# Half of a table's layout copies issued during the weight loads instead of during the first expert product

## The chip, the cores and the metric

One core of a Trainium2 chip. Engines named here: TensorE (PE; its weight loads are PEld), VectorE (DVE), ScalarE (ACT), GpSimd (POOL), and SyncE (SP), which issues nearly all DMA transfers. The core has 16 DMA engines. The metric is the device time of one execution in microseconds, lower is better.

## The reference

One inference step of a decoder layer for 512 prompt positions and 8 single-token samples (520 tokens, width 1024), all float32. First a mixing part: modulation from a condition vector, one input projection, a causal convolution of width 31 beside a state-space scan, one output projection. Then a channel part with retrieved experts, and a final norm. What matters here is the channel part, and the modulation and projections ahead of it:

```
sh1, sc1, g1, sh2, sc2, g2 = split(silu(c) @ w_ada + b_ada, 6)      # w_ada: 1024 x 6144, and 1024 x 2048 for the final norm
...
mix = concat([hc, hs]) @ w_out;  x = x + g1 * mix
h2 = modulate(rms_norm(x, norm2_g), sh2, sc2)
q = h2 @ w_q                                       # 8 heads x 2 halves x 64
s1, i1 = top_k(q1 . keys1, 16); s2, i2 = top_k(q2 . keys2, 16)
top_s, idx = top_k(s1 + s2 over all pairs, 16);  g = softmax(top_s)      # 128 experts of 16384 for each token
act = gelu(u_tab[idx] . h2);  out = sum_k g * act * v_tab[idx]      # tables u, v: 16384 x 1024
x = x + g2 * out
```

## The kernel before

**Stages.** The expert part is computed densely for most tokens: the first product multiplies the whole table u (128 tiles of 128 x 1024) with all 520 tokens, the activations are spilled to HBM, the chosen gates are built in HBM too (gate_spill), and the second product multiplies the table v (again 128 tiles) with the gated activations of the first 416 tokens (ND). The remaining 104 tokens are served row by row: their rows of v are gathered with indirect DMAs from an internal HBM tensor v_rows, in which each expert's row lies in one piece. Since the input v is stored tile by tile, v_rows is filled by 128 transfers HBM to HBM, `v_rows(n)` in the code, each of 512 KB in runs of 512 B. GpSimd starts the gathers of rows only in the second product, behind a wait for all 128 (`s_vrow`, line 643).

**The weight stream.** Ahead of the first product, 96 weight tiles go through the ring `raw` of four slots, in the order of `STREAM`: tiles 0 to 19 modulation (w_ada), 20 to 31 w_in, 32 to 43 w_ada, 44 to 47 w_glu (half size), 48 to 71 w_ada, 72 to 79 w_out, 80 to 87 w_ada, 88 to 95 w_q. A w_ada tile is used directly by TensorE in four float32 matmuls of 512 columns with 9 columns of weights (line 1403). Tiles of w_in, w_out and w_q are first split in a high and a low part by ScalarE and GpSimd (lines 671 and 553) into a ring of two, and used in 48 matmuls (line 1456); their slot in `raw` is free after the split. Between tile 63 and tile 64 TensorE computes the statistics of the convolution's norm (line 1470).

**What sets the order.** Every engine has its program written out by hand; the synchronisation is by semaphores. SP's program is one list of transfers and waits. `load(n)` waits until the tile four places before was used (`USED[n - NRAW]`) and then starts the transfer of tile n (line 437). All SP transfers go out in this order. After the stream, step m of the first product issues the next tile of table u (line 463), waits for the activation of that tile and spills it (line 484), issues v_rows transfers (9 in 8 steps, so that n = 127 goes out at step 113), then in part of the steps a gate spill (line 489).

Of the kernel before, what the change touches and what calls it, by code (L numbers as in the profile page):

```python
# [27 lines left out]
P = 128  # L28
D = 1024
KD = D // P  # L30
# [10 lines left out]
HEADS, NK, TOPK, DK = 8, 128, 16, 64  # L41
# [11 lines left out]
JB = 8  # L53
# [14 lines left out]
PRE = 120  # L68
VR0 = 6
VG = 2  # L70
HR = 2
NSMALL = 12
NMOD = 64
# [27 lines left out]
NPRE = len(STREAM)  # L101
# [12 lines left out]
def after(eng, sem, value):  # L114

    if isinstance(value, int) and value <= 0:
        return
    eng.wait_ge(sem, value)


def build(nc, dr, out):
    with ExitStack() as base:
        def sb(stack, name, shape, dt=F32):
            return stack.enter_context(nc.sbuf_tensor(name, shape, dt))

        def sem(name):
            return base.enter_context(nc.semaphore(name))
# [3 lines left out]
        vrd = nc.dram_tensor("v_rows", [P * NK, D], F32, kind="Internal").ap()  # L131
# [77 lines left out]
        with ExitStack() as tk:  # L209
            hl = sb(tk, "hl", [P, 2, 2, RAW], F32R)  # L210
            actr = sb(tk, "actr", [P, HR, T])
            selT = sb(tk, "selT", [P, 3, T])
# [32 lines left out]
            with ExitStack() as cs:  # L245
# [4 lines left out]
                sb(cs, "h2_tail", [P, 2 * KD * (T - ND) - D])  # L250
                vring = sb(cs, "v_rows_ring", [P, VG, NGT, D])
                hring = sb(cs, "hring", [P, 4, ND])
# [80 lines left out]
        s_act = sem("activation_ready")  # L333
        s_hst = [sem(f"activation_stored_{i}") for i in range(HR)]
        s_oh = sem("one_hots_ready")
# [9 lines left out]
        s_vrow = sem("v_rows_laid_out")  # L345
        s_idx = sem("row_indices_ready")
        s_ga = [sem(f"activations_gathered_{i}") for i in range(VG)]
        s_gv = [sem(f"v_rows_gathered_{i}") for i in range(VG)]
        s_wd = sem("row_weights_ready")
# [30 lines left out]
        def lows_ready(eng, n, halves):  # L380

            if n < NK + 2:
                eng.wait_ge(s_wlo, 2 * n + halves)
            else:
                eng.wait_ge(s_vlo, 2 * (n - NK - 2) + halves)
# [10 lines left out]
        def tokens_before(m):  # L396

            slots = (GATE1 - GATE0) * KD
            slot = min(slots, max(0, (m - GATE0) * KD))
            return -(-slot * ND // slots)  # L400
# [29 lines left out]
        @block.sync  # L430
        def _(sp):
            def load(n):
                kind, f = STREAM[n]
                if n >= NRAW:
                    sp.wait_ge(*USED[n - NRAW])
                w = 512 if kind == "glu" else RAW
                sp.dma_start(raw[:, n % NRAW, 0:w], dr["w_" + kind][f]).then_inc(s_raw[n % NRAW], 16)


            sp.dma_start(cT[:], dr["cT"]).then_inc(s_c, 16)  # L440
            load(0)
            for name, t in (("par", par[:]), ("bm", bm[:]), ("cm", cm[:]), ("h0", h0[:]),
                            ("cw", cw[:]), ("cvec", cvec[:]), ("bada", bada[:]), ("ngain", ngain[:])):
                sp.dma_start(t, dr[name]).then_inc(s_small, 16)
            for c in range(CT):
                sp.dma_start(stc[:, c, :, 0:CW - 1], dr["stc"][:, c]).then_inc(s_small, 16)

            load(1)
            for k in range(KD):
                sp.dma_start(x[:, k, :], dr["x"][:, k]).then_inc(s_xl, 16)  # L450
            for n in range(2, NPRE):
                load(n)
            sp.wait_ge(s_kz, 1)
            for half in range(2):
                rows = slice(DK * half, DK * half + DK)
                sp.dma_start(keys[rows, :, half, :], dr["keys"][rows]).then_inc(s_keys, 16)

            for m in range(NRAW):
                sp.wait_ge(*USED[NPRE - NRAW + m])
                sp.dma_start(raw[:, m, :], dr["u"][m]).then_inc(s_raw[m], 16)  # L460

            def peer_tile(n):
                sp.dma_start(raw[:, n % NRAW, :], dr["u"][n] if n < NK else dr["v"][n - NK])\
                    .then_inc(s_raw[n % NRAW], 16)

            def v_rows(n):

                b, q = divmod(n, KD)
                dst = vrd.rearrange("(i n) d -> i n d", n=NK)[:, b * JB:(b + 1) * JB, q * P:(q + 1) * P]
                sp.dma_start(dst, dr["v"][n].rearrange("p (j d) -> p j d", d=P)).then_inc(s_vrow, 16)  # L470

            def load_gates(b):
                sp.dma_start(GBP[b % 2][:, :, :, :].rearrange("p k j t -> p (k j t)"),
                             gpd[b].rearrange("p k n -> p (k n)")).then_inc(s_gl[b % 2], 16)

            def load_act(j):
                sp.dma_start(hring[:, j % 4, :], hd[j][:, 0:ND]).then_inc(s_hl[j % 4], 16)

            stored = 0
            for m in range(NK):  # L480
                sp.wait_ge(s_wlo, 2 * (m + 1))
                peer_tile(m + NRAW)
                sp.wait_ge(s_act, NTT + m + 1)
                sp.dma_start(hd[m], actr[:, m % HR, :]).then_inc(s_hst[m % HR], 16)
                for n in range(9 * m // 8, min(9 * (m + 1) // 8, NK)):
                    v_rows(n)
                while GBLK * (stored + 1) <= tokens_before(m):
                    sp.wait_ge(s_gev, SELC + GPB * (stored + 1))
                    sp.dma_start(gpd[:, :, stored, :].rearrange("b p n -> p b n"),
                                 stage[:, stored % 2].rearrange("p (b j) t -> p b (j t)", b=NB))\  # L490
                        .then_inc(s_gst[stored % 2], 16)
                    stored += 1
                if m == PRE:
                    for i in range(HR):
                        sp.wait_ge(s_hst[i], 16 * (m // HR))
                    for i in range(2):
                        sp.wait_ge(s_gst[i], 16 * ((NGS + 1 - i) // 2))
                    for j in range(4):
                        load_act(j)
                if m == PRE + 1:  # L500
                    load_gates(0)
                if m == PRE + 2:
                    load_gates(1)
                for j in H_AT.get(m - PRE, ()):
                    sp.wait_ge(s_w, j - 3)
                    load_act(j)
            for i in range(HR):
                sp.wait_ge(s_hst[i], 16 * NK // HR)

            for mm in range(NK):  # L510
                n = NK + mm
                if n + NRAW < 2 * NK:
                    lows_ready(sp, n, 2)
                    peer_tile(n + NRAW)
                if mm + 12 < NK:
                    sp.wait_ge(s_w, mm + JB + 1)
                    load_act(mm + 12)
                b = mm // JB
                if mm % JB == JB - 1 and b + 2 < NB:
                    sp.wait_ge(s_w, JB * (b + 2))  # L520
                    load_gates(b + 2)
            sp.wait_ge(s_hs, 3 * (KD + 1))
            for k in range(KD):
                sp.wait_ge(s_h, 2 * KD + k + 1)
                sp.dma_start(out["y"][:, k], yo[:, k, :]).then_inc(s_out, 16)
            sp.wait_ge(s_out, 16 * KD)

        @block.gpsimd
        def _(pool):
# [83 lines left out]
            def gather_acts(g):  # L613

                after(pool, s_wd, g - VG + 1)
                for c in range(NGT):
                    tok = g * NGT + c
                    pool.indirect_dma_start(ga[:, tok:tok + 1], None, hd.rearrange("n p (t o) -> (n p t) o", o=1),  # L618
                                            bass.IndirectOffsetOnAxis(ap=ida[:, tok:tok + 1], axis=0))\
                        .then_inc(s_ga[g % VG], 16)  # L620

            def gather_v(g, c):

                tok = g * NGT + c
                if c == 0:
                    after(pool, s_vd, g - VG + 1)
                pool.indirect_dma_start(vring[:, g % VG, c, :], None, vrd,  # L627
# [1117 lines left out]
```

## Time and profile before

| what | value |
|---|---|
| three executions | 2028.24, 2029.47, 2036.38 us; median 2029.47 |
| profiled execution | 2028.24 us, of it span 2026.4 us |
| TensorE busy | 1926.8 us (95%) |
| VectorE, ScalarE, GpSimd busy | 60%, 35%, 33% |
| mean granted clock of TensorE | 0.961 |
| HBM read, written | 364.78 MB, 132.35 MB |

The span is the time from the first to the last instruction on the core. The page divides it into stretches and groups; the chain of waits is followed back from the last instruction and tells which work set the end. In the rows of windows the DMA share is the mean busy share of the 16 DMA engines, and GB/s what they moved; a transfer from HBM to HBM is counted there once.

### The profile page before, as it was taken

To read this page: it belongs to the slowest core of one execution; us is meant where nothing else is said; L and a number is where in the kernel's file an instruction comes from. 1 tells how busy PE (TensorE), PEld (TensorE's weight loads), DVE (VectorE), ACT (ScalarE), POOL (GpSimd) and SP (SyncE) were. 2 spreads that over 40 slices of the span, in tenths; PEclk is the share of its full clock that TensorE was granted. 3 is DMA by queue.
4 is the path that set the end of the run, shared out by engine and by line. 5 is a ranking of instruction groups with operands and counts; after the bars stand their busy time and mean duration, and the time that the engine had idled before them with its cause. 6 is when DMAs were issued, how large, how long until landed. Compare 5 with 4: busy or idle time off the path is not lost.

```text
span 2026.4 us, 32668 instructions
## 1 busy us (share of the span) xinstructions
PE 1926.8 (95%) x12935; PEld 1735.1 (86%) x12935; DVE 1223.0 (60%) x3096; ACT 701.4 (35%) x1233; POOL 671.0 (33%) x544
## 2 busy tenths in 40 slices
PE   7988997998999999999999999999999999999996
PEld 2774662967999999999999999999889988989886
DVE  4858952230899993777667665056555655555463
ACT  1312113233333334444444444343333333333233
POOL 1541010232455554333333333453333333333300
PEclk9989579999999999999999999999999999999998
DMA  7535025241689887888788888688777777777741
GB/s 236 164 85 118 1 95 201 79 135 52 189 240 251 237 241 218 240 247 255 240 253 261 258 253 245 220 284 295 288 249 281 287 277 270 274 264 279 258 156 53
DMA packets 305111, 432.15 MB, mean 213 GB/s; under 512 B 23264, under 2 KB 225168, under 8 KB 302912
## 3 DMA queue, kind: packets, MB, share of 16 engines
q1 hardware_dynamic: 285456, 372.64, 58.1%
q0 software_dynamic: 19504, 57.44, 8.4%
q8 instruction: 102, 1.67, 0.3%
q14 instruction: 49, 0.40, 0.1%
HBM read 364.78 MB, written 132.35 MB: 245 GB/s over the span
## 4 chain that ended last, share of the span: by engine, by line
PE 87%; DMA 5%; DVE 4%; ACT 2%; issue 1%; SPq 1%; POOL 0%; DVEq 0%; ACTq 0%
PE ps L1631 36%; PE ps L1658 25%; PE ps L1456 6%; PE ps L1620 5%; PE ps L1403 4%; DMA gbp<-gate_spill 4%; PE ps L1610 2%; PE ps L1537 2%; PE ps L1535 1%; PE ps L1470 1%; PE ps L1579 1%; PE ps L1420 1%; PE ps L1552 1%; PE ps L1430 1%; DMA raw<-in_w_ada 1%
## 5 line engine op out<-in xcount | busy, mean ns | idle before, releaser
L1631 PE MATMUL ps<-h,hl 128*128 128x256 f32 (+1 forms) x6144 | 831.2, 288 | 0.0
L1631 PEld LDWEIGHTS ps<-h,hl 128*128 128x128 f32 x6144 | 764.1, 189 | 0.1
L1658 PEld LDWEIGHTS ps<-WH,hl 128*128 128x128 f32 x3072 | 575.5, 189 | 42.3 <-issue 21.8
L1658 PE MATMUL ps<-WH,hl 128*128 128x416 f32 x3072 | 593.2, 353 | 13.8 <-DVE x_res L1367 12.5
L799 ACT ACTIVATE hl<-raw 128x512 fp32r<-128x512 f32 x512 | 320.8, 629 | 734.4 <-PE ps L1631 485.1
L610 POOL TENSOR_TENSOR hl<-raw,hl 128x512 fp32r<-128x512 f32 x260 | 357.6, 1376 | 516.5 <-ACT hl L799 516.0
L1360 DVE TENSOR_TENSOR hl<-raw,hl 128x512 fp32r<-128x512 f32 x252 | 173.4, 692 | 222.0 <-ACT hl L799 222.0
L1290 DVE TENSOR_SCALAR ohA<-ps,selT 128x128 f32<-128x128 f32 x416 | 145.5, 350 | 138.7 <-PE ps L1620 127.8
L618 POOL DMA_INDIRECT gathered_act<-act_spill,act_index x104 | 103.7, 997 | 339.3 <-DVE Wd L1207 312.5
L1291 DVE TENSOR_SCALAR ohB<-ps,selT 128x128 f32<-128x128 f32 x416 | 167.3, 402 | 0.0
L1620 PE MATMUL ps<-ohB,ohA 128*128 128x128 f32 x832 | 159.5, 273 | 1.5 <-DVE ohB L1291 1.5
L852 ACT ACTIVATE WH<-wf 128x416 fp32r<-128x416 f32 x128 | 70.2, 552 | 203.1 <-DVE wf L1321 203.1
L1403 PE MATMUL ps<-raw,sil 128*9 128x512 f32 x256 | 117.2, 621 | 14.9 <-DMA raw<-in_w_ada 14.2
L1620 PEld LDWEIGHTS ps<-ohB,ohA 128*128 128x128 f32 x832 | 128.8, 189 | 1.7 <-ACT selT L870 1.7
L1456 PE MATMUL ps<-rows_hi,hlm 128*128 128x256 f32 (+1 forms) x640 | 108.6, 290 | 19.4 <-DVE stc_sb L1070 9.5
L1321 DVE TENSOR_TENSOR wf<-hring,gbp 128x416 f32<-128x416 f32 x128 | 79.1, 619 | 75.7 <-DMA gbp<-gate_spill 75.1
L553 POOL TENSOR_TENSOR hlm<-raw,hlm 128x1024 fp32r<-128x1024 f32 x20 | 55.6, 2784 | 176.1 <-ACT hlm L671 176.0
L627 POOL DMA_INDIRECT v_rows_ring<-v_rows,v_row_index x104 | 102.3, 984 | 34.2 <-issue 31.2
L1403 PEld LDWEIGHTS ps<-raw,sil 128*9 128x9 f32 x256 | 22.5, 93 | 104.6 <-issue 78.3
L845 ACT ACTIVATE stage<-ps 128x512 f32<-128x512 f32 x104 | 111.0, 1068 | 0.5
L1456 PEld LDWEIGHTS ps<-rows_hi,hlm 128*128 128x128 f32 x640 | 91.9, 195 | 21.9 <-issue 18.3
L1367 DVE SCALAR_TENSOR_TENSOR x_res<-ps,mods,x_res 128x416 f32<-128x416 f32 x128 | 82.6, 645 | 8.4 <-PE ps L1658 8.2
(277 smaller groups left out, 1549.6 us busy)
## 6 DMA issues: line engine op xcount, KB each, us to landing
raw<-in_u SPq DMA_DIRECT2D x128, 512.0 KB, 6.4
v_rows<-in_v SPq DMA_DIRECT2D x128, 512.0 KB, 5.7
raw<-in_v SPq DMA_DIRECT2D x128, 512.0 KB, 4.5
act_spill<-actr SPq DMA_DIRECT2D x128, 260.0 KB, 2.6
raw<-in_w_ada SPq DMA_DIRECT2D x64, 512.0 KB, 4.5
gate_spill<-stage SPq DMA_DIRECT2D x26, 1024.0 KB, 7.5
hring<-act_spill SPq DMA_DIRECT2D x128, 208.0 KB, 2.8
gbp<-gate_spill SPq DMA_DIRECT2D x16, 1664.0 KB, 7.8
```

Of the source, the lines that this page charges most:

```text
L610: pool.tensor_tensor(hl[:, n % 2, 1, c], raw[:, n % NRAW, c], hl[:, n % 2, 0, c].bitcast(F32), ALU.subtract).then_inc(s_wlo, 1)
L618: pool.indirect_dma_start(ga[:, tok:tok + 1], None, hd.rearrange("n p (t o) -> (n p t) o", o=1), bass.IndirectOffsetOnAxis(ap=ida[:, tok:t ...
L799: act.activation(hl[:, n % 2, 0, c], raw[:, n % NRAW, c], ACT.Copy).then_inc(s_whi, 1)
L845: act.activation(stage[:, step % 2, :, 4 * i:4 * i + 4].rearrange("p j t -> p t j"), ps[:, 4 + g % 2, :].rearrange("p (t j) -> p t j", t=4 ...
L1290: dve.tensor_scalar(ohA[:, s, :], ps[:, 7, 0:P], selT[:, 0, tok:tok + 1], None, ALU.is_equal)
L1291: dve.tensor_scalar(ohB[:, s, :], ps[:, 7, 0:P], selT[:, 1, tok:tok + 1], selT[:, 2, tok:tok + 1], ALU.is_equal, ALU.mult).then_inc(s_oh, 1)
L1360: dve.tensor_tensor(hl[:, n % 2, 1, c], raw[:, n % NRAW, c], hl[:, n % 2, 0, c].bitcast(F32), ALU.subtract).then_inc(s_vlo, 1)
L1403: last = pe.matmul(ps[32 * c:32 * c + 1 + TS, 6 + h, :], sil[:, q, :], raw[:, n_ % NRAW, h * 512:(h + 1) * 512], start=q == 0, stop=q == K ...
L1456: last = pe.matmul(ps[:, bank + h, 0:b - a], ring[:, k % 2, w, q * P:(q + 1) * P], rows[r][:, q, a:b], start=i == 0 and (w, r) == (0, 0), ...
L1620: pe.matmul(ps[:, 4 + g % 2, i * P:(i + 1) * P], ohA[:, tok % OHR, :], ohB[:, tok % OHR, :], start=True, stop=True).then_inc(s_tok, 1)
L1631: last = pe.matmul(ps[:, 2 * (m % 2) + h, 0:b - a], hl[:, m % 2, w, q * P:(q + 1) * P], h2[:, r, q, a:b], start=q == 0 and (w, r) == (0, 0 ...
L1658: last = pe.matmul(ps[:, mm % 2, 0:ND], hl[:, mm % 2, w, j * P:(j + 1) * P], WHL[b % 2][:, r, j, :], start=j == 0 and (w, r) == (0, 0), st ...
```

## The change

A constant `EARLY_ROWS = 64` is added. Of the 128 v_rows transfers, n = 0 to 63 are issued in pairs behind `load(n)` of tiles 56 to 87 of the weight stream. The others, 64 to 127, are issued one in each of the steps 0 to 63 of the first product. The helper moves up in the function; its body is the same.

```
+EARLY_ROWS = 64
...
             for n in range(2, NPRE):
                 load(n)
+                i = n - (NPRE - 8 - EARLY_ROWS // 2)
+                if 0 <= i < EARLY_ROWS // 2:
+                    v_rows(2 * i)
+                    v_rows(2 * i + 1)
...
-                for n in range(9 * m // 8, min(9 * (m + 1) // 8, NK)):
-                    v_rows(n)
+                if m + EARLY_ROWS < (NK if EARLY_ROWS else PRE):
+                    v_rows(m + EARLY_ROWS)
```

SP's list before the change, from the tiles of w_glu to those of w_q (L437 is `load`; "x24" means that 24 such transfers follow each other):

```order
L437 DMA raw<-in_w_glu 128x512 x4
L437 DMA raw<-in_w_ada 128x1024 x24
L437 DMA raw<-in_w_out 128x1024 x8
L437 DMA raw<-in_w_ada 128x1024 x8
L437 DMA raw<-in_w_q 128x1024 x8
```

And with the change, the first part of the same place (line numbers are one higher; L456 is the transfer in `v_rows`):

```order
L438 DMA raw<-in_w_glu 128x512 x4
L438 DMA raw<-in_w_ada 128x1024 x9
L456 DMA v_rows<-in_v 128x8x128 x2
L438 DMA raw<-in_w_ada 128x1024
L456 DMA v_rows<-in_v 128x8x128 x2
L438 DMA raw<-in_w_ada 128x1024
L456 DMA v_rows<-in_v 128x8x128 x2
```

The run of 24 w_ada loads is cut after its ninth, tile 56, by a pair of v_rows; from there a pair stands behind each load. The place where the pairs end, the last of the second eight w_ada tiles and w_q, with the change:

```order
L438 DMA raw<-in_w_ada 128x1024
L456 DMA v_rows<-in_v 128x8x128 x2
L438 DMA raw<-in_w_ada 128x1024
L456 DMA v_rows<-in_v 128x8x128 x2
L438 DMA raw<-in_w_ada 128x1024
L456 DMA v_rows<-in_v 128x8x128 x2
L438 DMA raw<-in_w_q 128x1024 x8
```

Each of the last w_ada loads has two v_rows ahead of it and two behind; the first load of w_q stands behind the pair of tile 87, and the seven that follow it have none between them.

In the first product, SP's list before, steps 5 to 7 (L463 the tile of u, L484 the activation spill, L470 the v_rows):

```order
L484 DMA act_spill<-actr 128x520
L470 DMA v_rows<-in_v 128x8x128
L463 DMA raw<-in_u 128x1024
L484 DMA act_spill<-actr 128x520
L470 DMA v_rows<-in_v 128x8x128 x2
L463 DMA raw<-in_u 128x1024
L484 DMA act_spill<-actr 128x520
```

And with the change, two steps of it (L474, L489, L456):

```order
L474 DMA raw<-in_u 128x1024
L489 DMA act_spill<-actr 128x520
L456 DMA v_rows<-in_v 128x8x128
L474 DMA raw<-in_u 128x1024
L489 DMA act_spill<-actr 128x520
L456 DMA v_rows<-in_v 128x8x128
```

The double transfer of every eighth step is gone, and behind step 63 there is none at all.

## Rows read from the trace of the kernel before

**Rows 1.** The page: engines, the chain's shares, DMA issues (KB each, us to landing)
```profile
PE 1926.8 (95%) x12935; PEld 1735.1 (86%) x12935; DVE 1223.0 (60%) x3096; ACT 701.4 (35%) x1233; POOL 671.0 (33%) x544
...
PE 87%; DMA 5%; DVE 4%; ACT 2%; issue 1%; SPq 1%; POOL 0%; DVEq 0%; ACTq 0%
...
raw<-in_u SPq DMA_DIRECT2D x128, 512.0 KB, 6.4
v_rows<-in_v SPq DMA_DIRECT2D x128, 512.0 KB, 5.7
raw<-in_v SPq DMA_DIRECT2D x128, 512.0 KB, 4.5
```

**Rows 2.** Windows: stretch, its length, busy us (count) by engine, clock, DMA share, GB/s
```profile
core 0: us, PE busy (x) PEld busy (x) DVE busy (x) ACT busy (x) POOL busy (x), PEclk, DMA share, GB/s
293.00:322.00 29.00, 26.87 (x70) 5.92 (x69) 0.15 (x2) 2.03 (x2) 0.56 (x1) 1.00 0.89 299
322.00:338.00 16.00, 12.78 (x39) 8.30 (x39) 5.31 (x8) 3.72 (x5) 0.00 (x0) 0.79 0.03 11
...
385.00:415.00 30.00, 29.97 (x216) 26.92 (x215) 6.20 (x19) 6.05 (x8) 8.56 (x4) 1.00 0.17 54
...
300.00:424.00 124.00, 110.90 (x560) 71.44 (x559) 33.86 (x59) 37.91 (x46) 20.88 (x9) 0.93 0.43 143
...
521.00:555.00 34.00, 34.00 (x286) 34.00 (x285) 31.39 (x154) 10.91 (x24) 14.89 (x13) 1.00 0.88 243
555.00:567.00 12.00, 12.00 (x102) 12.00 (x102) 11.79 (x7) 3.63 (x8) 9.02 (x5) 1.00 0.98 270
...
600.00:700.00 100.00, 100.00 (x835) 100.00 (x834) 94.67 (x297) 31.94 (x71) 55.72 (x35) 1.00 0.88 241
...
1278.50:1296.00 17.50, 17.50 (x148) 17.50 (x148) 2.03 (x7) 8.67 (x17) 7.65 (x7) 1.00 0.50 167
```

**Rows 3.** Waits of TensorE, 507 to 1342 us; windows of line 1631's matmuls alone
```profile
PE ps L1620 <- DVE ohB L1291: 1.5, 1, 1.5
...
1270.00:1340.00 70.00, 69.95 (x582) 69.77 (x581) 1.00 0.71 236
```

**Rows 4.** The chain of waits, 286 to 510 us: start, length, what
```profile
291.50 27.51 PE ps L1403 x64
...
345.81 4.56 DMA raw<-in_w_out
...
357.06 19.69 PE ps L1456 x144
...
384.25 5.75 PE ps L1456 x48
390.00 0.88 PE ps L1430 x4
...
421.52 4.31 DMA raw<-in_w_q
...
431.48 43.11 PE ps L1456 x336
```

**Rows 5.** Line 437 (weight loads): one at 300.2 us; landings, issued 293:302, then 376:412
```profile
L437 SPq DMA_DIRECT2D raw<-in_w_ada x1: 328/328/328, 300.2 to 300.2; - x1
...
DMA to landing us min/median/max: 4.4/4.5/4.6
...
DMA to landing us min/median/max: 3.3/3.4/3.4
```

**Rows 6.** Tile v_rows (ns; us to landing); then SP's timeline near 555 us
```profile
L470 SPq DMA_DIRECT2D v_rows<-in_v x128: 539/540/1628, 516.4 to 1260.1; - x128
...
DMA to landing us min/median/max: 4.2/5.8/9.8
...
555.30 1.30 SPq L470 DMA_DIRECT2D v_rows<-in_v  x2
556.65 1.57 SPq L463 DMA_DIRECT2D raw<-in_u  x1
```

More of the change, by code:

```diff
@@ L450, in _, with v_rows @@
                 sp.dma_start(x[:, k, :], dr["x"][:, k]).then_inc(s_xl, 16)
+            def v_rows(n):
+                b, q = divmod(n, KD)
+                dst = vrd.rearrange("(i n) d -> i n d", n=NK)[:, b * JB:(b + 1) * JB, q * P:(q + 1) * P]
+                sp.dma_start(dst, dr["v"][n].rearrange("p (j d) -> p j d", d=P)).then_inc(s_vrow, 16)
             for n in range(2, NPRE):
                 load(n)
+                i = n - (NPRE - 8 - EARLY_ROWS // 2)
+                if 0 <= i < EARLY_ROWS // 2:
+                    v_rows(2 * i)
+                    v_rows(2 * i + 1)
             sp.wait_ge(s_kz, 1)
@@ L464, in peer_tile @@
                     .then_inc(s_raw[n % NRAW], 16)
[L466 to L470, printed above, removed]
             def load_gates(b):
```

## Prediction

> **What bounds the kernel now.** I read the page first [rows 1]: TensorE is busy 95% of a span of 2026.4 us, and 87% of the chain that ended last is its matmuls. The execution took 2028.24 us, 1.8 us more than its span; the median of the three runs is 2029.47, so a sum made against this execution stands 1.2 us under the median. Next the stretches that the change touches, by windows [rows 2]. The transfers that are moved lie now in the first expert product, from 516 us on. There the DMA engines are busy (0.88 from 600 to 700 us), but TensorE is busy all of the time, and the table of waits shows it idle for 1.5 us in all between 507 and 1342 us [rows 3]. It runs 835 matmuls in 100 us with the moved transfers beside it (600:700 [rows 2]) and 582 in 70 us where there are none (1270:1340 [rows 3]), 120 ns each both times. So the first product is bound by TensorE; lighter DMA queues there can give back 1.5 us.
>
> Where they are put, from the load of weight tile 56 on (tiles counted from 0 in the order of STREAM), it is another picture. The chain of waits from 286 to 510 us [rows 4] runs through the modulation matmuls of line 1403 (64 in 27.51 us, so 1.72 us for a tile of four), then through a load (in_w_out, 4.56 us), the output projection, four and more modulation tiles, again a load (in_w_q, issued at 421.52, 4.31 us), and the query projection from 431.48. The DMA engines are at 0.89 from 293 to 322 us, with 299 GB/s [rows 2]: the modulation tiles are fetched hardly faster than they are used. There is no spare DMA time beside them; it lies from 322 to 338 and in the output projection (0.17 from 385 to 415).
>
> **The change, part by part.** (a) 64 of the 128 v_rows transfers are issued by SP in pairs behind the loads of tiles 56 to 87: 16 modulation tiles, 8 of w_out, 8 modulation tiles. (b) The other 64 stay in the first product, one in each of its first 64 steps instead of 9 in 8 steps. (c) No wait is added and nothing changes on the other engines. What costs is order: all of these transfers stand in SP's one queue, so each load from tile 57 to tile 88 (the first of w_q) has the pairs of the loads before it ahead of it.
>
> The price of a load on the DMA engines: 29 us x 0.89 = 25.8 us for 29 x 299 KB = 8.67 MB, 16.5 tiles of 524 KB, so 1.57 us [rows 2]. A load with nothing beside it lands after 3.4 us [rows 5], so 1.8 us of a landing are fixed.
>
> The price of one v_rows transfer (524 KB read, 524 KB written, in runs of 512 B; the byte counts of the rows take it once). A step of the first product without v_rows and gate spills moves one expert tile and one activation spill, 524 + 266 KB: 17.5 us x 0.50 = 8.75 us for 2.92 MB, 3.70 steps, 2.36 us a step. With one v_rows a step (521:555): 34 x 0.88 = 29.9 us for 8.26 MB, 6.29 steps of 1.314 MB, 4.76 us a step; less 2.36, that is 2.40 us. With 9 in 8 steps (600:700): 88 us for 24.1 MB, 17.5 steps of 1.380 MB, 5.03 us; less 2.36, over 1.125: 2.37 us. The one stretch in which the engines are full is 555:567 (0.98), behind a step that issues two [rows 6]: 11.8 us for 3.24 MB, which is about two steps with three v_rows (3.15 MB): 11.8 x 3.15/3.24 - 2 x 2.36 = 6.7 us, 2.24 each. I take c = 2.25, as the full engines are the case after the change, where starts and ends of transfers overlap. The ends: not under a plain load of as many bytes, 1.57; not over its own landing (median 5.8 [rows 6]) less the fixed 1.8 and the 0.8 of the spill ahead of it, 3.2.
>
> The Trainium skill (HBM Reference, Specifications) has about 358 GB/s for a core beside a busy neighbour and about 425 measured for a core alone; counting the read and the write of a v_rows, 1.049 MB, the second makes an estimate of 2.5 us each, and would put the sum 14 us higher. The full stretch above moved, with both sides of its three v_rows counted, 4.8 MB in 12 us, some 400 GB/s, so the trace is near that rule and over the lower figure.
>
> The sum. The load of tile 56 is not delayed: issued when the matmuls of tile 52 end, at 300.2, it lands some 4.5 us later, at 304.7 [rows 5]. From there to the landing of tile 88 the queue has 32 loads and 64 v_rows to serve. If the engines never run empty, tile 88 lands at 304.7 + 32 x 1.57 + 64c = 354.9 + 64c. Before it lands at 421.52 + 4.31 = 425.83. So the delay is 64c - 70.9: the 70.9 is what these engines idle now in that stretch (43% busy from 300 to 424 [rows 2], 71 us free; the same by another way). With c = 2.25: 144.0 - 70.9 = +73.1 us.
>
> Do the engines run empty? A pair and a load take 6.07 us. Tiles 57 to 71 are used in 1.72 us, so TensorE waits for each; four slots keep three loads and their pairs queued. Statistics of the convolution (319 to 335) fall beside transfers and cost nothing. Tile 72 lands at 304.7 + 16 x 6.07 = 401.8, its two halves are split, and the output projection starts near 406.6 instead of 357.06 (+49.5). It needs 6.63 us a tile (384.25 to 390.88 [rows 4]), slightly more than the queue, ends near 459, and tile 80 is used by 464. Only then can load 84 go out; the queue has work until 302.9 + 28 x 6.07 = 473. So it stays full with 9 us to spare; under c = 1.88 it would run empty and the delay would shrink more slowly (at 1.57: 29.6 + 24 x 0.31 = +37). At the end tiles 84 to 87 with their pairs hold tile 88, the query projection begins 5.65 us after it (431.48 - 425.83) near 504.6 instead of 431.5, and all behind it, being TensorE's own chain, moves by the same.
>
> What else: SP issues 64 more DMAs here at 0.54 us each (35 us [rows 6]), while it would otherwise wait for a slot to come free: 0. (b) gives at most the 1.5 us above: I take 0. TensorE idles more in the modulation tiles. The granted clock stood at 0.79 from 322 to 338 [rows 2], a stretch in which it was idle for 3 us; the first three tiles of the output projection took 19.69 us where three at full clock take 17.25, and the first seven of the query projection 43.11 instead of 40.25 [rows 4]. The former is hidden behind the full queue after the change; the latter is already paid, and could grow by up to 3 us. I take 0 and keep it for the range. Forecast: 2028.24 + 73.1 = 2101.3, say 2101 us.
>
> **Rivals.** (1) A v_rows costs the engines no more than a load of as many bytes. For it: its runs are 512 B, no shorter than what moves without loss, if bytes alone count; and loads with long runs are at 1.57. Against it: 2.24 to 2.40 in three stretches. It gives +37, 2065 us. The Trainium skill (DMA: Bandwidth & Descriptors, Specifications) puts the shortest transfer for line rate at 512 B, which would make this the result. (2) Pairs back to back are slower than single ones, with nothing but HBM-to-HBM packets in flight for most of the time: c near 3.0, +121, 2149 us. For it that some of the 128 took up to 9.8 us to land [rows 6]; against it the full stretch, in which the double lies. (3) Not slower: the engines serve a load's packets beside those of the v_rows ahead, so that loads keep their 1.72 us pace and the v_rows fill the 71 idle us here and the idle time behind it. The place is the landing of tile 57; it decides if that stays under 6 us. Then nothing is lost in the stretch, the first product gains its 1.5, and the time is 2027. Against it: an expert tile issued right behind a v_rows lands after 6.4 us, where the tiles of the second product, with none ahead, take 4.5 [rows 1]; the load does wait for what is ahead of it. That the code does not do what it says I exclude: the order of SP's queue shows the 32 pairs.
>
> **How the numbers follow.** Forecast 0.74 (c from 1.85 to 2.75, +47 to +105); rival 1 0.13; rival 2 0.10; rival 3 0.03. The range 2068 to 2132 leaves out the upper tail of the forecast, most of rival 1 and rival 2. A change of under 0.5% (10 us) could not be told from none in this kernel. Slower by more than 0.5%: 0.74 + 0.13 + 0.10 = 0.97; within it 0.02; faster 0.01, both out of rival 3.
>
> **What would show it.** DMA share near 0.95 without a break from 303 to about 500 us, where it is 0.43 now, and none of the 322 to 338 gap. TensorE waiting for raw<-in_w_ada some 4.3 us for each tile, where now tile follows tile in 1.72. Landings of the ada loads near 20 us instead of 4.5, since three loads and their pairs are ahead. The output projection starting near 407, the query projection near 505, the first expert product near 581 instead of 507.6. In the first product 120 ns for each matmul as before, and the same length of it. I am wrong if the query projection starts before 460 or after 535 (the price), or if the first product gets shorter by more than 2 us (what hides (b)).

## The result

The changed kernel takes 2086.77 us (median of 4 runs, 2084.49 to 2088.34), the kernel before 2028.86 in the same comparison: a ratio of 1.028 (95% interval 1.0248 to 1.0311), 57.9 us slower. Forecast were 2101 us and a range of 2068 to 2132. The execution that was profiled first took 2106.24 us, its span 2104.4. It is not used for the total: of its 78 us more than before, 59.2 lie ahead of the first product and 18.8 in the second, where a second profile of the same kernel shows none (below). All that follows is read from stretches ahead of the second product.

The page of the changed kernel (engines, the chain's shares, the issue of v_rows), against [rows 1]:

```profile
PE 1950.3 (93%) x12935; PEld 1734.4 (82%) x12935; DVE 1219.7 (58%) x3096; ACT 699.9 (33%) x1233; POOL 667.2 (32%) x544
...
PE 83%; DMA 7%; DVE 5%; ACT 2%; issue 1%; SPq 1%; POOL 0%; DVEq 0%; ACTq 0%
...
v_rows<-in_v SPq DMA_DIRECT2D x128, 512.0 KB, 6.5
```

Windows of the changed kernel, to be held against [rows 2]:

```profile
322.00:338.00 16.00, 7.13 (x13) 0.95 (x12) 0.00 (x0) 0.00 (x0) 0.00 (x0) 0.89 1.10 297
...
300.00:400.00 100.00, 59.36 (x119) 17.12 (x117) 9.48 (x9) 15.13 (x19) 2.34 (x1) 0.76 1.02 289
400.00:480.00 80.00, 69.81 (x444) 56.65 (x444) 28.75 (x57) 23.32 (x28) 18.58 (x8) 0.91 0.95 263
...
600.00:700.00 100.00, 100.00 (x835) 100.00 (x834) 94.43 (x310) 31.49 (x70) 55.03 (x35) 1.00 0.86 230
```

The gap of 322 to 338 us is gone (share 0.03 before), the engines are full from 300 to 400 and nearly so to 480, and TensorE is busy 59% of the time from 300 to 400. A share above 1 means that the busy times of packets are added up where they overlap. From 600 to 700 nothing has changed but the load on the DMA engines: 835 matmuls in both.

The chain of waits of the changed kernel, 286 to 620 us (start, length, what), the places that answer to [rows 4]:

```profile
336.17 8.25 DMA raw<-in_w_ada
...
360.56 6.58 PE ps L1475 x16
...
390.27 9.32 DMA raw<-in_w_out
...
405.44 19.84 PE ps L1461 x144
...
469.77 7.80 DMA raw<-in_w_ada
...
479.28 8.15 DMA raw<-in_w_q
...
490.99 42.87 PE ps L1461 x336
```

TensorE now waits for the load of 13 of the 23 modulation tiles from 57 on (line 1408, four matmuls each; 33.3 us in all, 4.5 at most). The tiles 64 to 68 and 80 to 84 have landed when it comes to them, behind the statistics of the convolution and behind the output projection. The tile on which the output projection waits is issued at 390.27 instead of 345.81 and lands after 9.32 us instead of 4.56. The output projection starts at 405.44 (+48.4), the query projection at 490.99 (+59.5). The statistics of the convolution (line 1475, 351 to 367) lie beside transfers for most of their time, but not to their end, as SP's timeline shows next.

SP's timeline of the changed kernel (start, length, line, what), and of the tile v_rows the SP instruction's length in ns and the landings of those issued from 290 to 500 us:

```profile
330.89 3.33 SPq L438 DMA_DIRECT2D raw<-in_w_ada  x1
334.26 1.86 SPq L456 DMA_DIRECT2D v_rows<-in_v  x2
336.17 3.63 SPq L438 DMA_DIRECT2D raw<-in_w_ada  x1
...
359.90 1.66 SPq L456 DMA_DIRECT2D v_rows<-in_v  x2
368.98 0.33 SPq L438 DMA_DIRECT2D raw<-in_w_ada  x1
...
448.76 0.33 SPq L438 DMA_DIRECT2D raw<-in_w_ada  x1
449.14 1.25 SPq L456 DMA_DIRECT2D v_rows<-in_v  x2
463.19 0.33 SPq L438 DMA_DIRECT2D raw<-in_w_ada  x1
463.56 1.25 SPq L456 DMA_DIRECT2D v_rows<-in_v  x2
```

```profile
L456 SPq DMA_DIRECT2D v_rows<-in_v x64: 538/649/2354, 301.6 to 478.2; - x64
...
DMA to landing us min/median/max: 6.0/7.5/9.8
```

SP itself is held: a load that took 0.33 us to issue [rows 5] takes 2.8 to 4.4 behind a pair (303 to 349 us), and the pair another 1.6 to 2.5. The queue does not take all that SP could issue, only about four transfers; the rest of the wait is spent on SP and not between issue and landing. So landings are 8 to 10 us and not the 20 that I expected, and the time from one tile to the next is the same as if all stood in the queue. The rows show two holes. SP has issued the pair of tile 67 at 359.90 and then waits until 368.98, when tile 64 has been used, which TensorE reaches only behind the statistics; the engines run out of work just before (DMA share 0.26 from 367.5 to 370.5 us). And it has issued the pair of tile 83 at 449.14 and waits until 463.19, when tile 80 has been used.

The first product, matmuls of line 1631 before and 1636 after (ns shortest, median, longest; first and last start):

```profile
L1631 PE MATMUL ps<-h,hl x6144: 276/283/468, 507.2 to 1340.7; 128*128 128x256 f32 x100, 128*128 128x264 f32 x99
```

```profile
L1636 PE MATMUL ps<-h,hl x6144: 276/283/467, 566.4 to 1399.9; 128*128 128x256 f32 x100, 128*128 128x264 f32 x99
```

833.5 us from the first to the last start both times. The lighter queue of part (b) gave nothing back. Part (b) alone was not timed: a kernel that leaves out v_rows 0 to 63 (e1_late_only) gave no time, so this rests on the length of the first product in the traces.

### The profile page after: what moved, and what is told of

It is laid out like the page before. It is cut to its first block, busy times and chain, and to the rows that moved or that the text cites. A ratio compares the mean times of both kernels' runs of the same rounds, so it can differ in the third digit from the quotient of the medians.

```text
span 2104.4 us, 32668 instructions
## 1 busy us (share of the span) xinstructions
PE 1950.3 (93%) x12935; PEld 1734.4 (82%) x12935; DVE 1219.7 (58%) x3096; ACT 699.9 (33%) x1233; POOL 667.2 (32%) x544
## 4 chain that ended last, share of the span: by engine, by line
PE 83%; DMA 7%; DVE 5%; ACT 2%; issue 1%; SPq 1%; POOL 0%; DVEq 0%; ACTq 0%
PE ps L1636 35%; PE ps L1663 24%; PE ps L1461 6%; PE ps L1625 4%; PE ps L1408 4%; DMA raw<-in_w_ada 3%; DMA gbp<-gate_spill 3%; PE ps L1615 2%; PE ps L1542 2%; PE ps L1475 1%; PE ps L1540 1%; PE ps L1584 1%; DVE wf L1326 1%; PE ps L1425 1%; ACT hl L804 1%
## 5 line engine op out<-in xcount | busy, mean ns | idle before, releaser
L1408 PE MATMUL ps<-raw,sil 128*9 128x512 f32 x256 | 132.7, 679 | 48.7 <-DMA raw<-in_w_ada 48.1
```

Of the source, the lines that this page charges most:

```text
L1408: last = pe.matmul(ps[32 * c:32 * c + 1 + TS, 6 + h, :], sil[:, q, :], raw[:, n_ % NRAW, h * 512:(h + 1) * 512], start=q == 0, stop=q == K ...
```

## The experiments

All kernels are built from the changed one. In the diffs `EARLY_AT` maps a tile of the weight stream to the number of v_rows issued behind its load; what is not issued early goes out in the first product at the old rate, 9 in 8 steps (in the change again and in e8 one in each of the first 64 steps):

```
+EARLY_AT = {...}
+EARLY_ROWS = sum(EARLY_AT.values())
...
                 load(n)
+                for _ in range(EARLY_AT.get(n, 0)):
+                    v_rows(next(early))
...
+                for n in range(min(EARLY_ROWS + 9 * m // 8, NK), min(EARLY_ROWS + 9 * (m + 1) // 8, NK)):
+                    v_rows(n)
```

The kernel before, timed beside each group, had medians of 2031.27, 2030.80 and 2031.85 us; a ratio is that to its own group. The starts are from the profiled execution of each, before: 357.06, 431.48.

| kernel | early copies | median us | ratio (95%) | output projection starts | query projection starts |
|---|---|---|---|---|---|
| the change again | 64, tiles 56 to 87 | 2089.76 | 1.0288 (1.0269 to 1.0307) | 405.27 | 490.84 |
| e2_ada_pairs | 32, tiles 56 to 71 | 2070.16 | 1.0197 (1.0172 to 1.0222) | 398.74 | 472.98 |
| e3_out_pairs | 16, tiles 72 to 79 | 2034.93 | 1.0012 (0.9996 to 1.0027) | 366.06 | 440.38 |
| e4_end_pairs | 16, tiles 80 to 87 | 2040.39 | 1.0056 (1.0038 to 1.0074) | 355.06 | 440.44 |
| e5_idle_40 | 40 behind tile 47 | 2031.29 | 1.0011 (0.9994 to 1.0029) | 355.98 | 429.95 |
| e6_singles_32 | 32 singles, 56 to 87 | 2049.24 | 1.0109 (1.0071 to 1.0146) | 373.96 | 451.10 |
| e7_pool_queue_32 | 32 on GpSimd's queue | 2059.00 | 1.0143 (1.0111 to 1.0175) | 383.32 | 457.45 |
| e8_long_runs | 64, rows of 4 KB | 2071.32 | 1.0199 (1.0164 to 1.0234) | 388.51 | 470.77 |
| e9_idle_64 | 64 behind tile 47 | 2068.22 | 1.0174 (1.0153 to 1.0196) | 399.33 | 473.82 |
| e10_free_places | 64: 44 behind 47, pairs 74 to 83 | 2032.62 | 1.0005 (0.9990 to 1.0020) | 357.41 | 432.02 |

**The change once more (e0_again).** No edit.

> The changed kernel once more, with a new profile. The first one took 2106 us while profiled, against 2084 to 2088 otherwise, and 18.8 of its 78 us lay in the second product (681.4 us against 662.6), which the change does not touch. Theory (the change costs only ahead of the first product, the 18.8 is that one execution's): median 2085 to 2090, query projection at 490 +- 4, second product 660 to 670 us. Rival (the change lengthens the second product too): again 675 or more there.

Measured: 2089.76 us, query projection at 490.84, second product from 1401.2 to the end of the span at 2084.1, 682.9 us (684.1 before; 702.9 in the first profile, counted the same way; the expectation counted from the first to the last start of the product's matmuls, which gives 661.4 here). So the theory holds: the change costs nothing in the second product, and the 18.8 us were that one execution's. What made them I did not find. The windows of this profile also show the larger hole:

```profile
400.00:455.00 55.00, 49.73 (x379) 49.16 (x380) 12.14 (x30) 14.98 (x16) 16.76 (x7) 0.91 1.04 286
455.00:460.00 5.00, 4.98 (x35) 4.39 (x34) 1.02 (x4) 0.66 (x2) 0.59 (x1) 1.00 0.30 89
460.00:463.00 3.00, 2.99 (x9) 1.14 (x10) 1.77 (x3) 1.26 (x1) 1.22 (x1) 1.00 0.00 0
...
463.00:480.00 17.00, 11.02 (x24) 1.84 (x22) 13.80 (x21) 6.25 (x10) 0.00 (x0) 0.96 0.98 287
```

From 455 to 463 us the engines are at 0.30 and then 0.00, so they stand still for some 6.5 us, between full stretches on both sides. My sum had them full throughout. The hole at 368 is there again too (0.53 from 367.5 to 370.5).

**The three places apart (e2, e3, e4).**

```
+EARLY_AT = {n: 2 for n in range(56, 72)}     # e2_ada_pairs
+EARLY_AT = {n: 2 for n in range(72, 80)}     # e3_out_pairs
+EARLY_AT = {n: 2 for n in range(80, 88)}     # e4_end_pairs
```

> Pairs of v_rows only behind the modulation tiles 56 to 71 (32 transfers); the other 96 go out in the first product at the old rate. Theory (one queue in order, price c = 2.07 us as the changed kernel showed): tile 72 lands at 304.7 + 16 x (1.57 + 2 x 2.07) = 396, so the output projection starts near 405 and the query projection 46 to 48 us later than before, total 2075 to 2078. Rival (only the number of early copies counts, not their place): half of the 58 us, so 2058.

> Pairs only behind the w_out tiles 72 to 79 (16 transfers), the rest in the first product at the old rate. Theory: a pair and a load take 5.7 us, the output projection 6.63 us a tile, so they are hidden: 0 to +3 us, 2028 to 2032. Rival (number alone counts): 16/64 of 58 us, so +14.5, 2043.

> Pairs only behind the modulation tiles 80 to 87 (16 transfers), the rest in the first product at the old rate. Theory: the first eight are hidden by the output projection; load 84 goes out at 414.7 as before, and tile 88 lands after 5 loads and 8 v_rows: 414.7 + 5 x 1.57 + 8 x 2.07 + 1.8 = 440.9 instead of 425.8, query projection +13 to +15, total 2042 to 2044. With e2 and e3 the three parts then add up to the change's 58 us. Rival (the last part is hidden too, the cost is all in tiles 56 to 71): 0 to +3.

The ratios add up, 1.97 + 0.12 + 0.56 = 2.65% against 2.80 and 2.88 for the whole, and their sizes do not go by number: 32 copies cost 39 to 40 us, two times 16 about 2 and 11. That tells the theory of place from the rival of number (e2 and e3 do; e4 alone would not, as the 14.5 us of the rival lie in its interval). Chain of waits of e2, e3 and e4:

```profile
386.35 5.52 DMA raw<-in_w_out
...
398.74 19.51 PE ps L1461 x144
...
463.02 4.48 DMA raw<-in_w_q
```

```profile
333.73 6.82 PE ps L1475 x16
...
351.02 9.19 DMA raw<-in_w_out
...
366.06 19.59 PE ps L1461 x144
```

```profile
329.61 3.89 PE ps L1475 x16
...
418.20 8.26 DMA raw<-in_w_ada
...
428.09 8.80 DMA raw<-in_w_q
...
440.44 42.32 PE ps L1461 x336
```

In e2 the last in_w_out that is waited for lands at 391.87. Which tile is it? In e3 no copy stands ahead of tile 72, yet the load that the output projection waits for takes 9.19 us instead of 4.56. It is tile 73: ScalarE splits tiles 72 and 73 before it splits the rows with which both are multiplied (line 671 twice, then 772), so the first pair of w_out stands in the way. That is 4.6 us for two copies, and about as much shows in e3's total (medians +3.7, the ratio +2.4 with 0 in its interval); of the other 4 to 5 us of its late start 3 come from the statistics, whose first 16 matmuls took 6.58 us in this execution and 3.72 before, and the rest was there ahead of them. With 17 loads and 32 copies from 304.7, e2 gives 391.87 - 304.7 - 17 x 1.57 = 60.5 us, 1.89 for a copy, where I had expected the 2.07 that the whole sum had suggested. So e2 came out 4 to 6 us earlier than expected, on the side of the theory. In e4 the last wait is the same as in the change (8.80 us, in_w_q), and the query projection starts 9.0 us late, or 11 against its own output projection, which started 2 us early. The expectation was 13 to 15; the ratio has +11 with 8 to 15 in its interval.

**Idle places (e5, e9, e10).**

```
+EARLY_AT = {47: 40}                                         # e5_idle_40
+EARLY_AT = {47: 64}                                         # e9_idle_64
+EARLY_AT = {47: 44, **{n: 2 for n in range(74, 84)}}        # e10_free_places
```

> 40 v_rows in a row behind the load of tile 47 (the last of w_glu), where SP waits from 190 to 281 us and the DMA engines stand still; the other 88 in the first product at the old rate. Theory: 40 x 2.07 = 83 us end at 273, before the next load is wanted: 0 +- 2 us, 2027 to 2031, though nearly as many copies are early as in the change. Rival (any early copies cost, by their number or by contention with the stage that runs there): 40/64 of 58 us, +36.

> All 64 early copies in a row behind the load of tile 47, where e5 had 40; the other 64 in the first product at the old rate. Theory (one queue, 2.02 us for each copy as e5 showed): they last from 192 to 321, tile 48 lands at about 323 instead of 285 and its matmuls start 32 us later than the 291.5 of before; nothing behind gains it back, total +32, 2061. Rival (64 early copies cost 58 us wherever they stand): 2087.

> 64 early copies as in the change, but only where the DMA engines are idle: 44 behind tile 47, pairs behind tiles 74 to 83. Theory (a copy costs only where a load that is soon wanted stands behind it; tile 73 is left without one ahead, as e3 showed that the output projection waits for it): 192 + 44 x 2.02 = 281, no delay; pair and load 5.6 us in the 6.63 of a w_out tile; total 0 to +4, 2028 to 2035. Rival (the number of early copies costs): 2087.

SP's timeline of e5, and its window from 190 to 275 us; then SP's timelines of e9 and of e10:

```profile
192.10 80.73 SPq L457 DMA_DIRECT2D v_rows<-in_v  x40
282.79 16.09 SPq L439 DMA_DIRECT2D raw<-in_w_ada  x7
```

```profile
190.00:275.00 85.00, 82.10 (x297) 54.62 (x296) 83.68 (x133) 9.58 (x20) 1.29 (x2) 0.54 1.02 250
```

```profile
190.69 133.07 SPq L457 DMA_DIRECT2D v_rows<-in_v  x64
323.81 11.48 SPq L439 DMA_DIRECT2D raw<-in_w_ada  x5
```

```profile
190.49 89.37 SPq L457 DMA_DIRECT2D v_rows<-in_v  x44
279.91 38.18 SPq L439 DMA_DIRECT2D raw<-in_w_ada  x20
```

Here nothing but copies is in the queue, so the price can be read off: 40 in 80.73 us, 64 in 133.07, 2.02 and 2.08 us each, at a share of 1.02. In e5 they end before the next load is wanted and cost nothing (1.0011, the interval holds 1). In e9 they hold that load until 323.81 instead of 281.01; it costs 1.74%, 35 to 36 us, where I had expected 32 (in the profiled execution the query projection starts 42.3 us late; behind the copies this load takes 7.49 us to land, and a second one is waited for, 5.22 us). In e10 the number of the change is issued early, 64, and the kernel is as fast as before (1.0005). So the 58 us are a matter of where the copies stand, and some 2 us a copy are paid only where a load that is wanted stands behind it. None of these is faster than the kernel before: early copies have nothing to give, since the first product never waited for the late ones.

**Singles (e6).**

```
+EARLY_AT = {n: 1 for n in range(56, 88)}
```

> One v_rows instead of two behind each of tiles 56 to 87 (32 transfers), the rest in the first product at the old rate. Theory, stage by stage: load and v_rows take 3.64 us against 1.72 of use, tile 72 lands at 362.9 instead of 350.4, output projection +12; then hidden until load 84, tile 88 lands 5 x 1.57 + 4 x 2.07 + 1.8 us after it, query projection +16, total 2045. Rival (the prediction's one-queue sum with engines never empty, 32c - 70.9, below zero): no delay, 2029. Rival (number alone): +29, 2058.

```profile
358.04 10.08 DMA raw<-in_w_out
```

```profile
342.00:350.00 8.00, 8.00 (x26) 2.97 (x25) 4.39 (x4) 3.43 (x5) 0.00 (x0) 1.00 0.29 87
```

1.09% is some 22 us (interval 14 to 30; the medians give 18, and the query projection of the profiled execution starts 19.6 us late), nearest to the theory's 16 and far from 0. The 29 of the rival of number lie at the edge of the interval; it is e2, e3 and e10 that rule this rival out. The rival of 0 was the sum of my prediction used without looking at the stages: it assumes that the engines have work all the time, which with singles they have not. The chain explains most of the rest: the output projection starts 16.9 us late and not 12, since it again waits for tile 73, one load and copy (3.7 us) more. From 304.7 to the landing at 368.12 there are 17 loads and 17 copies, which would be 2.16 us a copy if the engines had been full. They were not: SP issues nothing from 335.6 to 346.6, until tile 64 behind the statistics has been used, and from 340 to 350 the engines are idle for 6.8 us (window of e6 above). Without these it is 1.76 us a copy, so singles are not dearer than pairs.

**Another queue, and longer runs (e7, e8).** In e7 the 32 copies of e2 are issued by GpSimd; in e8 a copy writes its 512 KB in one piece, in rows of 4 KB, so that v_rows does not hold the experts' rows in order (the copy's layout is left out).

```
+            for n_ in range(32):                              # e7, GpSimd, ahead of the splits of w_out
...
+                pool.dma_start(dst_, dr["v"][n_].rearrange("p (j d) -> p j d", d=P)).then_inc(s_vrow2, 16)
...
+            def whole_rows(n):                                # e8, in place of v_rows for all 128
+
+                sp.dma_start(vrd[n * P:(n + 1) * P, :], dr["v"][n]).then_inc(s_vrow, 16)
```

> The 32 v_rows of e2 issued by GpSimd on its own queue, in a row from about 293 us, and none on SP's queue before the first product. Theory (what costs is that the loads stand behind the copies in one queue): the engines take turns between the two queues, the loads pass, and the delay is under 15 us (2029 to 2043). Rival (what costs is the time of the engines, whatever the queue): as e2, +46 to +48.

> As the change, in place and number, but every copy is a plain one of 512 KB to 512 KB in rows of 4 KB, so that v_rows does not hold the experts' rows in order (the copy's layout is left out). Theory 1 (the runs of 512 B set the price over a load's 1.57): c near 1.6, delay about +37, 2066. Theory 2 (the HBM-to-HBM traffic of both sides sets it, whatever the runs): c stays near 2.07, delay +58, 2087.

The same window, 303 to 343 us, of e2, of e7 and of e8 (share and GB/s are the last two columns), and v_rows of e7 (ns; us to landing):

```profile
303.00:343.00 40.00, 21.75 (x36) 2.83 (x33) 0.00 (x0) 0.00 (x0) 0.00 (x0) 0.83 1.06 292
```

```profile
303.00:343.00 40.00, 25.84 (x57) 6.27 (x58) 0.61 (x3) 2.03 (x2) 8.82 (x11) 0.87 1.00 368
```

```profile
303.00:343.00 40.00, 24.44 (x53) 5.76 (x52) 0.61 (x3) 2.03 (x2) 0.00 (x0) 0.80 1.00 383
```

```profile
L608 POOL DMA_DIRECT2D v_rows<-in_v x32: 874/874/936, 295.7 to 374.6; - x32
...
DMA to landing us min/median/max: 5.9/13.8/31.6
```

The engines are full in all three, but move 292, 368 and 383 GB/s. Between a load of 1.57 us and two copies, 292 GB/s is 1.80 us for 524 KB, so 1.91 for a copy of 512 B runs; 383 is 1.37, so 1.27 for one with rows of 4 KB. e8 thus speaks for its first theory: the short runs set the price over a load's. By itself it does not show that, as its copies also write to one contiguous place instead of rows spread over the table; e7 helps here (below). Its total is +40 us, near the 37 expected, though not by c near 1.6: the landing on which the output projection waits is 382.68, and the engines were not full all the way there (share 0.84 from 343 to 390; 0.03 from 350 to 358, where SP waits for tile 64 behind the statistics as in e6). A price under the expected one and idle engines that were not expected cancel in the total.

e7 fits neither side. Its 28 us are under e2's 39 and over the 15 at which I would have called the queue's order the whole cause. The loads do not pass freely: they land after 8.5 to 10.6 us in the chain of waits, about as in e2. But they get a larger part of the engines: from 303 to 343 us SP's queue moves 7.56 MB and GpSimd's 7.15, half each, where in e2 about one byte in three is a load's. And the engines move a quarter more in the same time. The packets of the whole execution, of e2 and then of e7 (packets, MB, share), show a difference between the two kinds of copies:

```profile
q1 hardware_dynamic: 285456, 372.64, 56.9%
q0 software_dynamic: 19504, 57.44, 8.4%
```

```profile
q1 hardware_dynamic: 252176, 355.86, 54.0%
q0 software_dynamic: 24112, 74.22, 10.8%
```

The 32 copies are 33280 packets on SP's queue (q1), 1040 for each, and 4608 on GpSimd's (q0), 144 for each, for the same 16.8 MB between the same places. In e8 a copy is 32 packets (129024 fewer for 128 copies). With one load to a copy, 368 GB/s is 1.28 us for an e7 copy by the sum above. So e7 keeps e2's places in HBM and changes the queue, e8 keeps the queue and changes the places, and both have few packets and a price near 1.3 us instead of 1.9. Few packets are what the rows show both to have, and the likely cause; no run changed their number alone.

## Why the prediction came out as it did

**Bound and mechanism.** The place (loads from tile 57 to 88 behind the pairs), the sign, the cover of the output projection and the zero of part (b) are as the prediction had them; the first product is 833.5 us between its first and last start in both. The time lies in the range, but three terms of the sum were off and partly cancel.

**The price of a copy** is the term that was mis-sized: 2.25 us, where it is 2.02 to 2.08 with nothing beside it and about 1.9 between loads. The row I took it from, 555:567, is the first in which the engines are full, but it divides what is left after two spills and two tiles by three, so an error in these goes to the copies. The other two rows (2.37, 2.40) add up busy time, which may overlap (the shares above 1 show that it can). These two reasons are argued, not tested. At the end of the sum: tile 88 lands at 479.28 + 8.15 = 487.4; less the 354.9 of the loads and less some 9.5 us of idle engines (next) that leaves 123.0 us for 64 copies, 1.92 each. Against 2.25 this is -21.0 us.

**"It stays full with 9 us to spare"** failed. The engines were idle for 6.5 to 8 us around 455 to 465 and for some 2 us at 368, which adds about +9.5. Two steps ahead of it made the larger hole. The queue was served faster than at 2.25 us a copy: with 1.92, a pair and a load take 5.41 us, and it is empty near 302.9 + 28 x 5.41 + 2 = 456 instead of 473. And I let the output projection start with tile 72, but it waits for tile 73, one pair and a load later: ScalarE begins the split of tile 72 at 393.6 and that of tile 73 at 399.6. Without these 6 us it would have started near 399.4, and load 84 would have gone out at 457; it started at 405.4, and load 84 went out at 463.2. That the forecast start (406.6) and the forecast use of tile 80 (464) came out within 1.2 us is luck: a price that was too high and a wait that was a tile too short cancelled. The smaller hole goes against "statistics of the convolution fall beside transfers and cost nothing": they hold back the use of tile 64, and with it load 68. Nor does TensorE wait for each of the tiles 57 to 71, only for ten of the fifteen, since 64 to 68 land during the statistics.

**From the landing to the query projection** are 3.6 us instead of 5.65: GpSimd's split of tile 88 took 2.36 us where before it took 4.44, so -2.1. The three together, -21.0 + 9.5 - 2.1 = -13.6, take the 73.1 to 59.5, and the query projection of the traces starts 59.4 to 59.5 us late. The timed runs lie at 57.9.

**The clock.** I kept up to 3 us for it and took 0. The first three tiles of the output projection took 19.84 us (19.69 before), the first seven of the query projection 42.87 (43.11). It was 0.

**Landings of 20 us** failed, without an effect on the time: SP is held, as shown above.

**The rivals.** Number 1 (a copy costs no more than a load of as many bytes) is what e8 shows for long rows: 1.27 us. For 512 B runs it is wrong, 1.9 to 2.1. The Trainium skill (DMA: Bandwidth & Descriptors, Specifications) puts the least transfer for line rate at 512 B; with engines full in all three, e2 moves 292 GB/s, and e8 and e7 with their fewer packets 383 and 368, so the measurement decides against it for SP's copies of 512 B runs from HBM to HBM. The estimate of 2.5 us that I worked out from the Trainium skill (HBM Reference, Specifications) by counting both sides of a copy against 425 GB/s is refuted as well: counted that way, e5 and e9 move 1.049 MB in 2.02 and 2.08 us, 500 to 520 GB/s. Number 2 (3.0 in pairs) is refuted by e5, 40 in a row at 2.02; singles (1.76 in e6) are little cheaper than pairs (1.89 in e2). Number 3 (loads pass) is refuted by the waits of TensorE; in e7 not even a second queue lets them pass freely, though it gives them half of the bytes.

## What to carry to other kernels

A transfer moved into another stage is free only where the DMA engines idle and no load that is soon wanted stands behind it in the same queue; find both by windows over short stretches, not by the share over the stage, and count its price once for each transfer ahead of the awaited one. Where a stage waits for several tiles, the sum must go to the last of them. Ask at each stage whether the loads can be issued at all: behind the statistics and behind the output projection no slot came free, and the engines stood still although transfers were left to do. And a stage that is bound by TensorE gives nothing back when its queues get lighter, so first ask what the move is to free.

## What the runs showed of the hardware

- A copy from HBM to HBM of 512 KB takes 2.02 to 2.08 us of all 16 engines in runs of 512 B (e5, e9), and between loads, by the sum above, 1.91 (e2) against 1.27 with rows of 4 KB (e8) and 1.28 on GpSimd's queue (e7).
- One full set of engines moved 292 GB/s from SP's queue alone and 368 GB/s with the same copies on GpSimd's queue, where a copy is 144 packets instead of 1040.
- SP's queue takes only some transfers of this size: in e5, with copies alone, SP issues one each 2 us and they land 8.5 us later (median), so about four are under way; more holds SP itself, here with 3.3 us on a load.
- The same 32 matmuls of the statistics take 3.72 + 3.89 us in e4 and 6.58 + 6.82 in e3, a factor of 1.76 between two executions of the same work. Before they were 3.72 + 6.65, the second part at a granted clock of 0.50, the lower of TensorE's two levels (1.2 of 2.4 GHz). A few us between single executions come from there.
